# Inverse roots by logarithm and exponential, and a last layer norm that writes its result alone, in a two-block transformer kernel

## The chip, the core and the metric

One core of a Trainium2 chip runs the whole program. The metric is device microseconds of one execution; a run's number is one execution, and the median of several is compared. The engines are TensorE (matrix products into PSUM, PE in the profile), VectorE (DVE), ScalarE (ACT), GpSimd (POOL) and the queues that issue DMAs (SP above all). They run side by side and meet only at semaphores.

## The reference, cut to what matters

The input `x` of 512 tokens x 1024 passes through two blocks of two layers each. The change touches three kinds of norms in them.

```python
# first block, layer 1: grouped attention, 16 query heads, 4 key heads of width 64
qx = apply_axial_rope(rms_norm(heads(px[..., :nq], ATT_HEADS), q_g), cos, sin)
k = rms_norm(heads(k, KV_HEADS), k_g)            # x * rsqrt(mean(x*x) + 1e-6) * g
...
# second block, both layers l: differential attention, 8 heads of width 128
w = p[:, :, 0] - lambda_full * p[:, :, 1]        # two softmaxes
o = einsum('bhqk,bkhe->bqhe', w, v)
o = _rms(o, subln, 1e-5) * (1.0 - lambda_init)
...
x = _layernorm(ALPHA * x + merged @ w_out[l], ln1_g[l], ln1_b[l])
f = square(relu(x @ mlp_w1[l])) @ mlp_w2[l]
x = _layernorm(ALPHA * x + f, ln2_g[l], ln2_b[l])   # the last one is the output
```

## The kernel before

All activations stay in SBUF, transposed: 128 partitions of features, tokens along the free axis, eight tiles `X[:, k, :]`. Products are made at nearly fp32 precision by splitting each factor into a rounded high part and a low part (`Hh` and `Hl`, `Wh` and `Wl` and so on): each product is three matmuls (`mm3`, L1138 to L1140). The weights come as one stream of 512 KB blocks, two buffers deep. SP loads a block into `raw`, ACT rounds it to `Wh` (`next_weights`, L370), POOL makes `Wl` in four quarters (L259), and TensorE waits for these.

Each engine's program is written out by hand, one function per engine and stage, and the order of instructions in it is the order of execution. Engines wait on counting semaphores. `tiles.take` on TensorE waits until one of four PSUM banks is free, `tiles.look` on ACT and DVE waits until the next bank is filled, and `free(b)` on DVE hands it back. A bank that DVE frees late therefore stops TensorE four tiles further on.

The differential attention (`diff_act`, `diff_dve`, `diff_pe`) loops over eight heads in each of the two layers. Head `h` makes its scores in four parts of 128 queries. DVE takes the row maxima (`maxima`, L3017), ACT the exponentials (`exps`, L940), DVE combines the two softmaxes (`combine`), TensorE transposes the weights (`turned_weights`, L1735), ACT and DVE take their high and low parts (L953, L2009). In between stand projections for the next head (`take_raw`, L947, reads them). The norm of the output of head `h - 1` is woven into head `h`. TensorE sums the squares by column (`square_sums`), ACT takes the root (`roots`, L984), and DVE inverts it and spreads it to a diagonal matrix (`diag_of_roots`, L3083 and L3084). TensorE multiplies that by ones to have the factor on all partitions (`spread_roots`), and DVE scales the output (`scale_output`, L1975) and frees the bank. The root of the last head is taken after the loop.

The first attention (`attention_act`, `attention_dve`, `attention_pe`) loops over four groups of eight units. It needs a root for the keys and first queries (14 columns) and one for the second queries (8 columns). The two for group `g + 1` are taken in units 3 and 6 of group `g` (`root`, L765; `inverse_roots` on DVE, L2753), the first two ahead of the loop.

A function of ACT needs its table loaded. The loads (ACT_TABLE_LOAD) aren't written in the kernel: the build puts one ahead of an instruction whose function isn't in the loaded set, and ahead of that instruction's wait.

The layer norm ends with one pass over eight tiles (`layer_norm` on DVE, `shifted_layer_norm` on ACT): DVE subtracts the mean (L1969) and scales (L2147, into one of four buffers of `M`), ACT adds the bias twice, into `Hh` (L452) and into `X` (L454 or L456), and DVE makes `Hl` (L2151) once `Hh` is there. `Hh` and `Hl` are the factors of the next projection. After the last layer there is none: SP stores the tiles of `X`, and one more block of the weight stream is rounded and split.

Of the kernel before, what the change touches and what calls it, by code (L numbers as in the profile page):

```python
# [23 lines left out]
P = 128  # L24
# [40 lines left out]
class DiffCounts:  # L65


    def __init__(self):
        self.scored, self.exps_done, self.maxima_ready, self.combined = Count(), Count(), Count(), Count()
        self.high_done, self.low_ready, self.raw_done, self.turned_ready = Count(), Count(), Count(), Count()  # L70
        self.operands_ready, self.values_ready = Count(), Count()
        self.output_done, self.roots_done, self.diag_ready, self.scaled = Count(), Count(), Count(), Count()


# [64 lines left out]
def build(nc, a, out, n_blocks, extra):  # L139
    with ExitStack() as ctx:  # L140
# [3 lines left out]
        def sem(name):  # L144
            return ctx.enter_context(nc.semaphore(name))
# [51 lines left out]
        high_done, low_ready, raw_done, turned_ready = sem("high_done"), sem("low_ready"), sem("raw_done"), sem("turned_ready")  # L197
        operands_ready, values_ready = sem("operands_ready"), sem("values_ready")
        output_done, roots_done, diag_ready, scaled = sem("output_done"), sem("roots_done"), sem("diag_ready"), sem("scaled")
        keys_scaled = sem("keys_scaled")  # L200
        spread_done, squared = sem("spread_done"), sem("squared")
        block = ctx.enter_context(nc.Block())
        ada_read = []
# [120 lines left out]
def layer_norm_scratch(v):  # L324

    M, sc = v["M"], v["sc"]
    scaled = [M[:, i * SEQ:(i + 1) * SEQ] for i in range(4)]
    return scaled, [sc[:, at:at + 4] for at in (32, 36, 40, 56)], sc[:, 0:8]


# [21 lines left out]
def act_program(nc, block, v, n_blocks, extra):  # L352
# [5 lines left out]
    def _(act):  # L358
# [81 lines left out]
                for k in CENTRED[m]:  # L440
                    updated_squares(k, X_SEGS)

        def shifted_layer_norm(bcol, residual):

            scaled, (_, _, variance, _), residual_b = layer_norm_scratch(v)
            tiles.skip(1)
            act.wait_ge(for_act, wants.next())
            give(variance, ACT.Sqrt, 4, bias=sc[:, 61:62])
            for k in range(KT):
                act.wait_ge(for_act, wants.next())  # L450
                bias = v["lvec"][:, bcol + k:bcol + k + 1]
                act.activation(v["Hh"][:, k, X0:TOK], scaled[k % 4], ACT.Identity, bias=bias).then_inc(handed, 1)  # L452
                if residual:
                    last = act.activation(X[:, k, X0:TOK], scaled[k % 4], ACT.Identity, scale=ALPHA, bias=residual_b[:, k:k + 1])  # L454
                else:
                    last = act.activation(X[:, k, X0:TOK], scaled[k % 4], ACT.Identity, bias=bias)  # L456
                last.then_inc(v["x_final"], 1)
# [162 lines left out]
def second_act(act, v, tiles, used, used_centred, give, from_bank, loop, l, mlp, shifted_layer_norm, wants,  # L620
               next_weights, diff_counts):
    lvec, sc, psum = v["lvec"], v["sc"], v["psum"]

    def gate_from(b, i, m):
        at = LVEC["b_gate"] + i * KT + m
        from_bank(b, SEQ, ACT.Sigmoid, bias=lvec[:, at:at + 1])

    def gate(i, m):
        gate_from(used(), i, m)

    def high_sums(ms):

        act.wait_ge(v["for_act"], wants.next())
        for m in ms:
            act.activation(v["Gh"][:, m, X0:TOK], v["M"][:, m * SEQ:(m + 1) * SEQ], ACT.Copy).then_inc(v["high_done"], 1)

    def branch(i, paired, begun):

        for m in range(0, KT, 2):
            if i == 2 and m == 6:  # L640
                high_sums(OUT_ORDER[:2])
            if m or not begun:
                gate(i, m)
                gate(i, m + 1)
            if paired:
                used(2)
            else:
                used()
                used()

    kv, kv_sq, q_sq, _, _, _ = latent_scratch(v)
    act.wait_ge(v["layer_loaded"], 64 + 16 * l)

    def latent_queries(t):
        b = tiles.look(act)
        g = lvec[:, LVEC["mla_q"] + t:LVEC["mla_q"] + t + 1]
        act.activation(v["Gh"][:, 4 + t, X0:TOK], psum[:, b, :], ACT.Copy, scale=g)
        act.activation(q_sq[t], psum[:, b, :], ACT.Square).then_inc(v["handed"], 1)
        next_weights()

    for t in range(2):
        b = tiles.look(act)
        act.activation(kv[t], psum[:, b, :], ACT.Copy, scale=lvec[:, LVEC["mla_kv"] + t:LVEC["mla_kv"] + t + 1])
        act.activation(kv_sq[t], psum[:, b, :], ACT.Square).then_inc(v["handed"], 1)
        next_weights()
    used()
    from_bank(tiles.look(act), 4, ACT.Sqrt, scale=1.0 / 256, bias=sc[:, 60:61])
    latent_queries(0)
    tiles.skip(1)
    latent_queries(1)  # L670
    b = tiles.look(act)
    for j in range(2):
        give(psum[:, b, j:j + 1], ACT.Exp, 1)
    latent_queries(2)
    latent_act(act, v, tiles, from_bank, next_weights, gate_from, gate, diff_counts)
    branch(0, True, True)

    diff_act(act, v, tiles, next_weights, gate_from, diff_counts)
    branch(1, False, True)
    memory_act(act, v, tiles, next_weights, gate, diff_counts)  # L680
    branch(2, True, True)
    high_sums(OUT_ORDER[2:])
    for m in range(KT):
        used_centred(m)
    shifted_layer_norm(LVEC["ln1_b"], True)
    mlp(X_SEGS, centred=True)
    shifted_layer_norm(LVEC["ln2_b"], False)
    act.wait_ge(v["x_final"], 2 * KT + 2 * KT * l)


# [19 lines left out]
def attention_act(act, v, tiles, next_weights, counts):  # L710
# [51 lines left out]
    def root(n):  # L762

        b = tiles.look(act)
        act.activation(roots[:, 0:n], psum[:, b, 0:n], ACT.Sqrt, scale=1.0 / 64, bias=v["sc"][:, 60:61]).then_inc(v["roots_done"], 1)  # L765

    def high_keys():
        act.activation(Kh[:], k32, ACT.Copy).then_inc(v["high_done"], 1)
# [159 lines left out]
def diff_act(act, v, tiles, next_weights, gate_from, counts):  # L928
# [52 lines left out]
    def roots():  # L981

        b = tiles.look(act)
        act.activation(soft[:, 8:12], psum[:, b, 0:4], ACT.Sqrt, scale=1.0 / P, bias=v["sc"][:, 61:62]).then_inc(v["roots_done"], 1)  # L984

    def high_output(head):

# [961 lines left out]
def dve_program(nc, block, v, a, out):  # L1949
# [7 lines left out]
    def _(dve):  # L1957
# [158 lines left out]
                tt(S1[:], S1[:], sq, ALU.add)  # L2116
            give_back()

        def layer_norm(gcol, bcol, residual):

            x = lambda k: X[:, k, X0:TOK]
            T, (centre, shift, variance, root), residual_b = layer_norm_scratch(v)
            if residual:
                ts(residual_b, lvec[:, bcol:bcol + KT], ALPHA, ALU.mult)
            b = look()
            sums = sc[:, 24:32]
            both_sums(sums, b, 8)
            stt(shift, sums[:, 0:4], 1.0 / D, centre, ALU.mult, ALU.subtract)
            for_pe()
            tt(root, shift, shift, ALU.mult)  # L2130
            stt(variance, sums[:, 4:8], 1.0 / D, root, ALU.mult, ALU.subtract)
            ts(variance, variance, 0.0, ALU.max)
            free(b)
            for_act()
            do(dve.reciprocal(root, take(4)))
            for_pe()
            give_back()
            dve.wait_ge(v["spread_done"], spread.next())
            for k in range(KT + 1):
                if k == 0:  # L2140
                    for early in range(2):
                        tt(x(early), x(early), psum[:, 6, :], ALU.subtract)
                    dve.wait_ge(v["spread_done"], spread.next())
                elif 1 < k < KT:
                    tt(x(k), x(k), psum[:, 6, :], ALU.subtract)
                if k < KT:
                    dve.scalar_tensor_tensor(out=T[k % 4], in0=x(k), scalar=lvec[:, gcol + k:gcol + k + 1], in1=psum[:, 4, :],  # L2147
                                             op0=ALU.mult, op1=ALU.mult).then_inc(v["for_act"], 1)
                if k > 0:
                    dve.wait_ge(v["handed"], took.next())  # L2150
                    last = dve.scalar_tensor_tensor(out=Hl[:, k - 1, X0:TOK], in0=T[(k - 1) % 4], scalar=lvec[:, bcol + k - 1:bcol + k],  # L2151
                                                    in1=Hh[:, k - 1, X0:TOK].bitcast(F32), op0=ALU.add, op1=ALU.subtract)
                    if k < KT:
                        last.then_inc(v["for_pe"], 1)
                    else:
                        do(last)
                        for_pe()
# [400 lines left out]
        for l in range(2):  # L2558
# [120 lines left out]
            for m in range(KT):  # L2679
                add_gated(m, X_SEGS, None, followed=True)  # L2680
                centred_sums(m)
            layer_norm(LVEC["ln2_g"], LVEC["ln2_b"], False)
            dve.sem_inc(v["layer_used"], 1)


def attention_dve(dve, v, look, free, do, tt, tt_last, ts, stt, counts):
# [60 lines left out]
    def inverse_roots(g, t):  # L2747
# [2 lines left out]
        dve.wait_ge(v["roots_done"], counts.roots_done.next())  # L2750
        free(b)
        n = 14 if t == 0 else 8
        do(dve.reciprocal(roots[:, 0:n], roots[:, 0:n]))  # L2753
        ts(root_q[g % 2][t], roots[:, n - 8:n], 64 ** -0.5, ALU.mult)
        if t == 0:
            dve.tensor_tensor(diag, ident.unsqueeze(1).broadcast_to([P, 6, P]), roots[:, 0:6].unsqueeze(2).broadcast_to([P, 6, P]),
# [245 lines left out]
def diff_dve(dve, v, look, free, do, tt, tt_last, ts, stt, tables, neg_lam, gain, gate, for_pe, counts):  # L3002
# [75 lines left out]
    def diag_of_roots(b):  # L3078
# [1 line left out]
        dve.wait_ge(v["roots_done"], counts.roots_done.next())  # L3080
        free(b)
        roots = soft[:, 8:12]
        do(dve.reciprocal(roots, roots))  # L3083
        dve.tensor_tensor(diag, ident.unsqueeze(1).broadcast_to([P, 4, P]), roots.unsqueeze(2).broadcast_to([P, 4, P]),  # L3084
                          ALU.mult).then_inc(v["diag_ready"], 1)

# [350 lines left out]
```

## Time and profile before

| | us |
|---|---|
| median of 3 runs | 4242.63 (4242.52 to 4244.4) |
| profiled execution | 4246.66 |
| its span, first to last instruction | 4243.5 |
| TensorE busy | 3966.4 |
| DVE, ACT, POOL busy | 2086.4, 1499.5, 1648.3 |

The span is what the trace covers, and all times in the rows below count from its start. Busy times are sums over the program; which engine bounds a stage is seen only in that stage, by the wait that ends last.

### The profile page before, as it was taken

Reading aid. Unit: us, or ns where it says so; the run is one execution under the profiler, and the core shown is the slowest. Engines: PE = TensorE matmul, PEld = TensorE weight load, DVE = VectorE, ACT = ScalarE, POOL = GpSimd, SP = SyncE. Lnnn points to the kernel's source line nnn. Section 1 sums busy time; section 2 is a strip of 40 time slices with the busy share of each in tenths; the row PEclk is TensorE's granted clock in tenths of the full one; section 3 lists DMA queues with packets and bytes.
Section 4 is the critical chain, followed back from the end, with each engine's and each line's share of the span. In section 5 each row is a group of like instructions: output and inputs, shape, how many; then the busy total and the mean of one; then the engine's idle time right before and its main releaser. Section 6 shows DMA issues by size and latency. Waiting matters only on the chain.

```text
span 4243.5 us, 59624 instructions
## 1 busy us (share of the span) xinstructions
PE 3966.4 (93%) x20860; PEld 3355.4 (79%) x20860; DVE 2086.4 (49%) x3372; ACT 1499.5 (35%) x2428; POOL 1648.3 (39%) x2044
## 2 busy tenths in 40 slices
PE   6898988999988979999999999999989999999997
PEld 6787788999977767888676688788876767887886
DVE  5556655223347765235736723533367476235225
ACT  3222222111236543222645534322246455333223
POOL 1111123333321105566243345466532433555565
PEclk9899999999989989999999999999999999999998
DMA  5333211211110002322121122232221211322232
GB/s 185 125 125 125 90 50 50 65 59 62 62 45 26 25 8 95 99 94 95 50 73 52 50 85 95 74 99 94 94 70 36 80 50 55 99 90 80 95 98 90
DMA packets 92746, 328.30 MB, mean 77 GB/s; under 512 B 10240, under 2 KB 12544, under 8 KB 92544
## 3 DMA queue, kind: packets, MB, share of 16 engines
q1 hardware_dynamic: 90928, 323.61, 23.3%
q8 instruction: 137, 2.24, 0.2%
q10 hardware_dynamic: 1616, 1.90, 0.2%
q14 instruction: 65, 0.53, 0.0%
HBM read 323.38 MB, written 2.10 MB: 77 GB/s over the span
## 4 chain that ended last, share of the span: by engine, by line
issue 65%; POOL 35%; POOLq 1%
POOL Wl L259 35%; POOLq L254 0%; POOLq L256 0%; POOLq L259 0%; POOLq L140 0%; POOLq L253 0%; POOLq L3429 0%
## 5 line engine op out<-in xcount | busy, mean ns | idle before, releaser
L259 POOL TENSOR_TENSOR Wl<-raw,Wh 128x256 fp32r<-128x256 f32 x2040 | 1648.1, 838 | 2594.7 <-ACT Wh L370 2594.2
L370 ACT ACTIVATE Wh<-raw 128x1024 fp32r<-128x1024 f32 x510 | 540.0, 1059 | 1697.4 <-PE psum L1140 1662.6
L1138 PE MATMUL psum<-Hh,Wh 128*128 128x512 f32 (+1 forms) x2704 | 1034.4, 383 | 49.6 <-DVEq L2012 18.3
L1139 PE MATMUL psum<-Hl,Wh 128*128 128x512 f32 (+1 forms) x2704 | 1015.4, 376 | 0.0
L1140 PE MATMUL psum<-Hh,Wl 128*128 128x512 f32 (+1 forms) x2704 | 1014.6, 375 | 0.0
L1138 PE MATMUL psum<-Gh,Wh 128*128 128x512 f32 (+3 forms) x2032 | 750.9, 370 | 26.0 <-DVEq L2012 16.3
L1139 PE MATMUL psum<-Gl,Wh 128*128 128x512 f32 (+3 forms) x2032 | 744.6, 366 | 0.0
L1140 PE MATMUL psum<-Gh,Wl 128*128 128x512 f32 (+3 forms) x2032 | 744.4, 366 | 0.0
L1138 PEld LDWEIGHTS psum<-Hh,Wh 128*128 128x128 f32 x2704 | 518.9, 192 | 151.2 <-issue 49.8
L1140 PEld LDWEIGHTS psum<-Hh,Wl 128*128 128x128 f32 x2704 | 517.7, 191 | 71.4
L1139 PEld LDWEIGHTS psum<-Hl,Wh 128*128 128x128 f32 x2704 | 518.8, 192 | 68.5 <-issue 1.6
L1138 PEld LDWEIGHTS psum<-Gh,Wh 128*128 128x128 f32 (+1 forms) x2032 | 382.8, 188 | 86.6 <-DVEq L2012 22.2
L1140 PEld LDWEIGHTS psum<-Gh,Wl 128*128 128x128 f32 (+1 forms) x2032 | 382.6, 188 | 51.4 <-issue 0.2
L1139 PEld LDWEIGHTS psum<-Gl,Wh 128*128 128x128 f32 (+1 forms) x2032 | 383.0, 188 | 50.4 <-issue 0.9
L1969 DVE TENSOR_TENSOR hand<-hand 128x512 f32<-128x512 f32 (+1 forms) x160 | 111.7, 698 | 432.1 <-ACT hand L380 415.1
L2168 DVE SCALAR_TENSOR_TENSOR X<-psum,mod,X 128x256 f32<-128x256 f32 (+1 forms) x160 | 84.5, 549 | 367.7 <-PE psum L1140 366.7
L2164 DVE SCALAR_TENSOR_TENSOR X<-X,psum 128x512 f32<-128x512 f32 x64 | 44.0, 688 | 244.9 <-PE psum L1140 243.9
L2198 DVE TENSOR_TENSOR Gl<-hand,Gh 128x512 fp32r<-128x512 f32 (+1 forms) x160 | 155.4, 971 | 5.5
L1978 DVE CAST Gh<-hand 128x512 fp32r<-128x512 f32 (+1 forms) x160 | 117.7, 736 | 5.5
L1969 DVE TENSOR_TENSOR S<-psum,hand 128x512 f32<-128x512 f32 x32 | 22.1, 692 | 195.7 <-PE psum L1140 195.2
L940 ACT ACTIVATE stage<-psum,soft 128x512 f32<-128x512 f32 x128 | 86.5, 685 | 85.0 <-DVE soft L3017 84.9
L380 ACT ACTIVATE hand<-psum 128x512 f32<-128x512 f32 (+3 forms) x180 | 90.3, 525 | 13.5 <-DVEq L2015 9.6
(345 smaller groups left out, 4746.4 us busy)
## 6 DMA issues: line engine op xcount, KB each, us to landing
raw<-in_wstream SPq DMA_DIRECT2D x510, 512.0 KB, 3.5
stage<-in_ada SPq DMA_DIRECT2D x80, 512.0 KB, 4.3
M<-in_ada SPq DMA_DIRECT2D x16, 512.0 KB, 6.4
X<-in_xT SPq DMA_DIRECT2D x1, 2048.0 KB, 14.6
out<-X SPq DMA_DIRECT2D x8, 256.0 KB, 2.0
X<-in_ctxT SPq DMA_DIRECT2D x1, 1024.0 KB, 9.9
M<-in_memT ACTq DMA_DIRECT2D x1, 1024.0 KB, 5.5
M<-in_axial ACTq DMA_DIRECT2D x1, 512.0 KB, 3.6
```

What stands on the lines that cost most here:

```text
L259: pool.tensor_tensor(Wl[:, s, c], raw[:, s, c], Wh[:, s, c].bitcast(F32), ALU.subtract).then_inc(w_low, 1)
L370: act.activation(Wh[:, s], raw[:, s], ACT.Copy).then_inc(v["w_high"], 1)
L380: last = act.activation(hand[p, s, cols], one, func, **k)
L940: last = act.activation(stage[:, s, c * SEQ:(c + 1) * SEQ], psum[:, 4 + 2 * j + c, :], ACT.Exp, bias=soft[:, 4 * j + c:4 * j + c + 1], acc ...
L1138: pe.matmul(dst, a[0], b[0], start=first, stop=False)
L1139: pe.matmul(dst, a[0], b[1], start=False, stop=False)
L1140: return pe.matmul(dst, a[1], b[0], start=False, stop=last)
L1969: do(dve.tensor_tensor(dst, x, y, op))
L1978: do(dve.tensor_copy(dst, x))
L2164: last = dve.scalar_tensor_tensor(out=X[:, m, t0:t0 + n], in0=X[:, m, t0:t0 + n], scalar=1.0, in1=psum[:, b, 0:n], op0=ALU.mult, op1=ALU.add)
L2168: last = dve.scalar_tensor_tensor(out=X[:, m, lo:hi], in0=psum[:, b, lo - t0:hi - t0], scalar=mod[:, part, m, c:c + 1], in1=X[:, m, lo:hi] ...
L2198: do(dve.tensor_tensor(Gl[:, m, t0:t0 + w], r, Gh[:, m, t0:t0 + w].bitcast(F32), ALU.subtract))
```

## The change

Both attentions' roots change in the same way. Where ACT took a square root and DVE its reciprocal, ACT now takes a logarithm, waits for it, and takes the exponential of minus half of it; DVE uses the result as it is. And the last layer norm of the program (layer 1, `followed=False`) no longer makes `Hh` and `Hl`: ACT adds the bias once, into `X`, and DVE's scaled tiles have eight buffers instead of four.

```diff
@@ layer_norm_scratch
-    scaled = [M[:, i * SEQ:(i + 1) * SEQ] for i in range(4)]
+    scaled = [M[:, i * SEQ:(i + 1) * SEQ] for i in range(KT)]
@@ shifted_layer_norm (ACT)
                 bias = v["lvec"][:, bcol + k:bcol + k + 1]
+                if not followed:
+                    act.activation(X[:, k, X0:TOK], scaled[k], ACT.Identity, bias=bias).then_inc(v["x_final"], 1)
+                    continue
                 act.activation(v["Hh"][:, k, X0:TOK], scaled[k % 4], ACT.Identity, bias=bias).then_inc(handed, 1)
@@ attention_act, root
-        act.activation(roots[:, 0:n], psum[:, b, 0:n], ACT.Sqrt, scale=1.0 / 64, bias=v["sc"][:, 60:61]).then_inc(v["roots_done"], 1)
+        act.activation(roots[:, 0:n], psum[:, b, 0:n], ACT.Ln, scale=1.0 / 64, bias=v["sc"][:, 60:61]).then_inc(v["logs_done"], 1)
+        act.wait_ge(v["logs_done"], counts.logs_done.next())
+        act.activation(roots[:, 0:n], roots[:, 0:n], ACT.Exp, scale=-0.5).then_inc(v["roots_done"], 1)
@@ diff_act, roots: the same on soft[:, 8:12], scale=1.0 / P
@@ layer_norm (DVE)
-            for k in range(KT + 1):
+            for k in range(KT + followed):
...
-                    dve.scalar_tensor_tensor(out=T[k % 4], in0=x(k), scalar=lvec[:, gcol + k:gcol + k + 1], in1=psum[:, 4, :],
+                    dve.scalar_tensor_tensor(out=T[k % 4 if followed else k], in0=x(k), scalar=lvec[:, gcol + k:gcol + k + 1], in1=psum[:, 4, :],
...
-                if k > 0:
+                if k > 0 and followed:
@@ inverse_roots (DVE, first attention) and diag_of_roots (DVE, differential attention)
-        do(dve.reciprocal(roots[:, 0:n], roots[:, 0:n]))
...
-        do(dve.reciprocal(roots, roots))
```

What this does to the order of instructions is seen at three places. The first is ACT in a head of the differential attention, from the last exponentials ahead of the root to the first ones behind it (`soft` holds the roots, `stage` the exponentials). Before:

```order
L940 ACTIVATE stage,soft<-psum,soft 128x512 x4
L947 ACTIVATE X<-psum 128x2x256
L370 ACTIVATE Wh<-raw 128x1024
L984 ACT_TABLE_LOAD
L984 ACTIVATE soft<-psum,sc 128x4
L953 ACTIVATE Hh<-psum 128x4x128
L940 ACT_TABLE_LOAD
L940 ACTIVATE stage,soft<-psum,soft 128x512 x2
```

And now, at the same place of the changed program (its line numbers differ a little):

```order
L946 ACTIVATE stage,soft<-psum,soft 128x512 x4
L953 ACTIVATE X<-psum 128x2x256
L371 ACTIVATE Wh<-raw 128x1024
L990 ACT_TABLE_LOAD
L990 ACTIVATE soft<-psum,sc 128x4
L992 ACT_TABLE_LOAD
L992 ACTIVATE soft<-soft 128x4
L959 ACTIVATE Hh<-psum 128x4x128
L946 ACTIVATE stage,soft<-psum,soft 128x512 x2
```

There are two loads as before; the second one moved from ahead of the exponentials `stage` to ahead of the small exponential that makes the root, and `Hh` stands behind both. At the other roots it is the same, and the whole program has 87 loads instead of 82.

The second place is DVE in the same head, around the diagonal matrix. Before:

```order
L3029 SCALAR_TENSOR_TENSOR stage<-stage,soft 128x512
L3083 RECIPROCAL soft<-soft 128x4
L3084 TENSOR_TENSOR diag<-const,soft 128x512
L2009 TENSOR_TENSOR Hl<-psum,Hh 128x4x128
L3017 TENSOR_REDUCE soft<-psum 128x2
```

Now:

```order
L3036 SCALAR_TENSOR_TENSOR stage<-stage,soft 128x512
L3090 TENSOR_TENSOR diag<-const,soft 128x512
L2017 TENSOR_TENSOR Hl<-psum,Hh 128x4x128
L3024 TENSOR_REDUCE soft<-psum 128x2
L3032 RECIPROCAL soft<-soft 128x2
```

The reciprocal of the root is gone, and the diagonal waits for the root itself. The reciprocal at the end (128x2) is the next one of `combine`, as before; nothing else changed its place.

The third place is DVE at the end of the last layer norm, its last tiles. Before:

```order
L2147 SCALAR_TENSOR_TENSOR M<-X,lvec,psum 128x512
L2151 SCALAR_TENSOR_TENSOR Hl<-M,lvec,Hh 128x512
L1969 TENSOR_TENSOR X<-X,psum 128x512
L2147 SCALAR_TENSOR_TENSOR M<-X,lvec,psum 128x512
L2151 SCALAR_TENSOR_TENSOR Hl<-M,lvec,Hh 128x512 x2
```

Now:

```order
L1977 TENSOR_TENSOR X<-X,psum 128x512
L2155 SCALAR_TENSOR_TENSOR M<-X,lvec,psum 128x512
L1977 TENSOR_TENSOR X<-X,psum 128x512
L2155 SCALAR_TENSOR_TENSOR M<-X,lvec,psum 128x512
L141 UNCONDITIONAL_BRANCH
```

The low parts `Hl` are gone from between the tiles and behind the last one.

## Rows read from the trace of the kernel before

**Rows 1.** the page, part 1: busy us, share of the span, instructions
```profile
PE 3966.4 (93%) x20860; PEld 3355.4 (79%) x20860; DVE 2086.4 (49%) x3372; ACT 1499.5 (35%) x2428; POOL 1648.3 (39%) x2044
```

**Rows 2.** groups, ACT: xcount | busy us, mean ns | idle before
```profile
L984 ACT ACT_TABLE_LOAD x16 | 20.5, 1283 | 0.3
```

**Rows 3.** order of time, ACT, third head of layer 0: start, us
```profile
2321.75 1.28 ACT L984 ACT_TABLE_LOAD   x1
2323.04 0.27 ACT L984 ACTIVATE soft<-psum,sc 128x4 f32<-128x4 f32 x1
...
2323.82 1.28 ACT L940 ACT_TABLE_LOAD   x1
...
2326.25 0.69 ACT L940 ACTIVATE stage<-psum,soft 128x512 f32<-128x512 f32 x1 [1.15 <-DVE soft L3017]
...
2328.05 0.60 ACT L947 ACTIVATE X<-psum 128x512 f32<-128x512 f32 x1 [0.35 <-PE psum L1140]
```

**Rows 4.** order of time, DVE, the same head
```profile
2323.44 0.18 DVE L3083 RECIPROCAL soft<-soft 128x4 f32<-128x4 f32 x1 [2.99 <-ACT soft L984]
...
2328.78 0.17 DVE L3025 RECIPROCAL soft<-soft 128x2 f32<-128x2 f32 x1 [2.56 <-ACT X L947]
```

**Rows 5.** waits of the whole program, TensorE: us in total, times, longest
```profile
PE psum L1735 <- DVEq L2005: 16.1, 12, 1.3
```

**Rows 6.** order of time, ACT, last head of layer 0
```profile
2453.97 0.60 ACT L947 ACTIVATE X<-psum 128x512 f32<-128x512 f32 x1 [0.69 <-PE psum L1140]
```

**Rows 7.** order of time, ACT, start of the program
```profile
6.03 0.22 ACT L380 ACTIVATE hand<-vec 128x16 f32<-128x16 f32 x1
...
75.27 1.28 ACT L380 ACT_TABLE_LOAD   x1
76.56 1.12 ACT L380 ACTIVATE hand<-tab,sc 36x512 f32<-36x512 f32 x2
```

**Rows 8.** order of time, TensorE, first attention
```profile
1235.87 1.01 PE L1188 MATMUL psum<-hand,const 128*128 128x384 f32 x1 [1.94 <-DVE hand L2756]
...
1306.10 0.82 PE L1188 MATMUL psum<-hand,const 128*128 128x384 f32 x2
...
1338.69 0.45 PE L1494 MATMUL psum<-Kh,Qh 64*128 64x384 f32 x2 [2.10 <-DVE Ql L2781]
```

**Rows 9.** order of time, DVE, first attention
```profile
1301.77 0.24 DVE L2753 RECIPROCAL ada_sum<-ada_sum 128x14 f32<-128x14 f32 x1 [0.97 <-ACT ada_sum L765]
...
1305.26 0.69 DVE L2009 TENSOR_TENSOR Gl<-psum,Gh 128x512 fp32r<-128x512 f32 x1
...
1331.92 0.20 DVE L2753 RECIPROCAL ada_sum<-ada_sum 128x8 f32<-128x8 f32 x1 [0.17 <-DVE M L1969]
```

**Rows 10.** stretches: length, busy us by engine, granted clock, DMA share, GB/s
```profile
2271.00:2274.00 3.00, 3.00 (x16) 2.46 (x15) 2.87 (x7) 1.12 (x2) 0.00 (x0) 1.00 0.51 178
2459.10:2462.10 3.00, 3.00 (x8) 2.32 (x7) 2.90 (x7) 1.39 (x4) 0.00 (x0) 0.50 0.60 175
1339.50:1342.50 3.00, 3.00 (x17) 2.56 (x15) 2.73 (x5) 0.81 (x2) 0.00 (x0) 0.50 0.00 0
2098.00:2112.20 14.20, 12.70 (x62) 9.52 (x61) 12.02 (x21) 9.47 (x21) 2.83 (x4) 1.00 0.12 38
2112.20:2127.40 15.20, 13.61 (x59) 10.13 (x58) 12.76 (x24) 9.59 (x20) 2.80 (x4) 0.89 0.15 52
```

**Rows 11.** order of time, DVE, last layer norm
```profile
4235.75 0.75 DVE L2151 SCALAR_TENSOR_TENSOR Hl<-M,lvec,Hh 128x512 fp32r<-128x512 f32 x1
4236.41 0.68 DVE L1969 TENSOR_TENSOR X<-X,psum 128x512 f32<-128x512 f32 x1
```

**Rows 12.** order of time, ACT, last layer norm
```profile
4237.91 0.72 ACT L452 ACTIVATE Hh<-M,lvec 128x512 fp32r<-128x512 f32 x1 [0.71 <-DVE M L2147]
4238.54 0.71 ACT L456 ACTIVATE X<-M,lvec 128x512 f32<-128x512 f32 x1
```

**Rows 13.** order of time, POOL, end of the program
```profile
4240.41 2.76 POOL L259 TENSOR_TENSOR Wl<-raw,Wh 128x256 fp32r<-128x256 f32 x4 [19.83 <-ACT Wh L370]
```

More of the change, by code:

```diff
@@ L71, in __init__ @@
         self.operands_ready, self.values_ready = Count(), Count()
+        self.logs_done = Count()
         self.output_done, self.roots_done, self.diag_ready, self.scaled = Count(), Count(), Count(), Count()
@@ L199, in build @@
         output_done, roots_done, diag_ready, scaled = sem("output_done"), sem("roots_done"), sem("diag_ready"), sem("scaled")
-        keys_scaled = sem("keys_scaled")
+        keys_scaled, logs_done = sem("keys_scaled"), sem("logs_done")
         spread_done, squared = sem("spread_done"), sem("squared")
@@ L441, in used_centred, with shifted_layer_norm @@
                     updated_squares(k, X_SEGS)
-        def shifted_layer_norm(bcol, residual):
+        def shifted_layer_norm(bcol, residual, followed=True):
             scaled, (_, _, variance, _), residual_b = layer_norm_scratch(v)
@@ L686, in second_act @@
     mlp(X_SEGS, centred=True)
-    shifted_layer_norm(LVEC["ln2_b"], False)
+    shifted_layer_norm(LVEC["ln2_b"], False, followed=l == 0)
     act.wait_ge(v["x_final"], 2 * KT + 2 * KT * l)
@@ L983, in roots @@
         b = tiles.look(act)
-        act.activation(soft[:, 8:12], psum[:, b, 0:4], ACT.Sqrt, scale=1.0 / P, bias=v["sc"][:, 61:62]).then_inc(v["roots_done"], 1)
+        act.activation(soft[:, 8:12], psum[:, b, 0:4], ACT.Ln, scale=1.0 / P, bias=v["sc"][:, 61:62]).then_inc(v["logs_done"], 1)
+        act.wait_ge(v["logs_done"], counts.logs_done.next())
+        act.activation(soft[:, 8:12], soft[:, 8:12], ACT.Exp, scale=-0.5).then_inc(v["roots_done"], 1)
     def high_output(head):
@@ L2117, in add_centred_square, with layer_norm @@
             give_back()
-        def layer_norm(gcol, bcol, residual):
+        def layer_norm(gcol, bcol, residual, followed=True):
             x = lambda k: X[:, k, X0:TOK]
@@ L2681, in _ @@
                 centred_sums(m)
-            layer_norm(LVEC["ln2_g"], LVEC["ln2_b"], False)
+            layer_norm(LVEC["ln2_g"], LVEC["ln2_b"], False, followed=l == 0)
             dve.sem_inc(v["layer_used"], 1)
```

## The prediction

> **What bounds the kernel now.** I read the page first: TensorE is busy 93% of the span [rows 1], so a change on ACT or DVE counts only where TensorE stands still for it. I then went to the three places that the diff touches and read, in each, ACT, DVE and TensorE in order of time, asking of every wait which engine's row ends last before it.
>
> In a head of the differential attention the reader is to follow one line of work from ACT's root to TensorE. ACT loads a function table (1.28 us), takes the root (0.27), copies Hh and loads the table of the exponentials (1.28). It then still idles 1.15 us for DVE's maxima, so the second load costs nothing now [rows 3]. DVE, meanwhile, waits 2.99 us for the root [rows 4]. It makes the diagonal, the low parts of the weights and the row maxima. Only then do the exponentials start, at 2326.25 [rows 3]. ACT reads the next projection at 2328.05, after 0.35 us of idling for TensorE. DVE has waited 2.56 us for that read and goes on at 2328.78 [rows 4]. The line ends on TensorE: the transposes of L1735 wait 1.34 us each time, in 12 heads, for the bank that DVE frees at the end of this line [rows 5]. So the line from root to bank bounds 12 of the 14 heads that take a root inside the loop, with only those 0.35 us between it and TensorE's own pace.
>
> At the end of the program the bound is DVE: three operations for each of eight tiles. ACT, and behind it a last block of weights on POOL, end the span [rows 11 to 13].
>
> **The change, part by part: the roots.** There are 16 roots in the differential attention of both layers [rows 2] and 8 in the first attention. Each was one load and one square root on ACT and a reciprocal on DVE. It becomes a load, a logarithm, a second load and an exponential, and DVE's reciprocal goes. The order of instructions shows the second load directly ahead of the exponential, inside the line. In return the load ahead of the later exponentials goes, but that one lay in ACT's idle time [rows 3]. So a load isn't saved: it moves from a covered place to the path.
>
> The added piece is the gap of 0.02 before a load, the load of 1.283 [rows 2], 0.01, and an exponential of 128x4. No row has that one. The nearest is 0.22 us for 128x16 from SBUF [rows 7], and the square root's 0.27 with its bias operand is the other bound [rows 3]; I take 0.21. The wait between logarithm and exponential should cost nothing, because the load lies in it: at the start of the program the logarithm of 76.56 follows its load of 75.27 without a gap, although it waits for the exponential just ahead in the same way [rows 7]. Off goes the reciprocal with its gap, 0.18 + 0.03 [rows 4]. So DVE gets its root 1.52 - 0.21 = 1.31 us later.
>
> What reaches TensorE in the 12 heads is 1.31 less the 0.35 that ACT idles at 2328.05, or 0.96. Consecutive ACT rows overlap by about 0.1, as 4237.91 + 0.72 against 4238.54 shows [rows 12], so ACT had a little more room: I take 0.85. The bounds are 0.7, if DVE's work beside POOL gets shorter by a tenth or so when it moves, and 0.96. 12 x 0.85 = 10.2 us. In the last head of each layer the room is 0.69 instead of 0.35 [rows 6], so 2 x 0.5 = 1.0. The sixteenth and eighth roots, taken after the heads, reach TensorE only behind a projection, with more room than 1.31; I count nothing. Without that cover they would cost 2 x 1.3.
>
> In the first attention the first root stands alone: TensorE waits 1.94 us for the diagonal [rows 8], and 1.25 are added (1.52 less 0.24 for the wider reciprocal [rows 9] and its gap). In groups 1 to 3 the root on the keys delays DVE's row maxima and the low parts behind them. These free a bank at 1305.26 + 0.69 = 1305.95, and TensorE takes it at 1306.10 [rows 8, 9]. That is no room, so 3 x 1.2 = 3.6. The exponentials behind it lose a load that lay bare on ACT, but DVE and TensorE are still at this bank, and I count no gain. The second root of a group is ready long before DVE asks for it at 1331.92 (0.17 of gap, behind its own work [rows 9]); there the missing reciprocal gains 0.24 in a line that ends in TensorE's wait of 2.10 [rows 8]. That is so in two of the three groups; in the other one DVE waits for TensorE anyway: -0.5. Together 1.25 + 3.6 - 0.5 = 4.4 us.
>
> **The last layer norm.** Per tile DVE loses the low part, a step of 0.66 us (4235.75 to 4236.41 [rows 11]). Six of these stand ahead of the last scaled tile, 4.0, and the first of them had also waited for ACT, 0.15. Of ACT's two operations per tile the first goes, and with it the 0.63 us from 4237.91 to 4238.54 [rows 12]. Then the last block of weights follows as before [rows 13]. -4.8 us in all. Behind it stand only the stores of the tiles and this block, and both start earlier by as much.
>
> **The clock.** TensorE's waits grow, and the granted clock answers to waits. After the 1.34 us of today it stays at 1.00 (2.4 GHz), as in the stretch from 2271.0. In the last head, where two shorter waits stand close together, it falls to 0.50 (1.2 GHz, the stretch from 2459.1), and so it does after 2.10 in the first attention (the stretch from 1339.5) [rows 8, 10]. The waits of the 12 heads become 1.34 + 0.85 = 2.2 us, on the side of the waits after which it fell. What a fall costs is read from two heads of the rope attention: 14.2 us at 1.00, 15.2 with a mean of 0.89 [rows 10], so 1.0 us a head. Bounds: none of the 12, or all of them, 12 us. I take 7 of 12, since like waits were seen to end in both: 7.0 us.
>
> **The sum.** 10.2 + 1.0 + 4.4 - 4.8 = 10.8, and 7.0 for the clock: +17.8 us. It is made against the profiled execution, whose span of 4243.5 lies in 4246.66 us, 4.0 above the median of the runs. Nothing outside the span changes, so the median should go from 4242.63 to 4260.4.
>
> **A rule against it.** First the row: between the exponential and the logarithm at the start of the program stands a load of 1.28 us at 75.27 [rows 7], and the order of the changed program has a load ahead of both functions at every root. The Trainium skill (ScalarE: Activation LUTs, Table sets: the hidden batching unit) says that one set holds exp and ln, so that a logarithm followed by an exponential needs one load. By this rule no root would need a load at all, as the exponentials around it use the same set; the rival below gives the time. The row speaks against it here.
>
> **Rivals.**
> - *No loads between the two functions.* The logarithm would start where the load did, and the root be ready 1.28 us earlier and without the reciprocal's 0.21, less 0.21 for the exponential. In the heads this gains nothing: ACT reads the projection when TensorE has made it, at 2328.05 [rows 3]. With -0.5 from the second roots and -4.8 from the layer norm it gives 4237.3, not slower. Speaking for it: the rule; against: the order and the load at 75.27. 0.03.
> - *The delay stays on ACT and DVE.* DVE waits 2.56 us at 2328.78 [rows 4], and the 1.31 could vanish in that wait. Then only -4.8 would be left, 4237.8, not slower. It decides at 0.35 us: were ACT's idling at 2328.05 longer than the delay, nothing would pass. Against it: the read at 2328.05 stands behind the delayed exponentials on ACT itself, so DVE's wait moves along. 0.05.
> - *The delay without the clock.* The waits of 2.2 us stay without a fall, as those of 1.34 do: +10.8, 4253.4. 0.18.
> - *The clock falls in all 12 heads* and in new places of the first attention: +23 or more, 4266. 0.09.
> - *My forecast*, the delay and a fall in 3 to 11 of the heads: 4260.4, on its own 4255 to 4265. 0.65.
>
> **Range and chances.** From 4249 to 4267: below lies what the first two rivals give and the thin end of the third (0.7 for 0.85 in the heads), above part of the fourth. 0.2%, or 8.5 us, is about what a measurement of this kernel can tell from no change. The forecast, the fourth rival and most of the third are slower by more: 0.87. The first two and the rest of the third are within it, 0.10. Faster by more would need a gain in the attentions that I don't see, 0.03.
>
> **What would show it.** In the profile after: 16 loads ahead of logarithms and 16 ahead of exponentials of 128x4, none ahead of the long exponentials that follow; DVE's wait for the root near 4.3 us instead of 2.99; the wait of L1735 at 2.0 to 2.3 in 12 heads, and heads longer by 0.85 us at the full clock and by some 1.85 where it falls; in the last layer norm two DVE operations per tile and 4.8 us less from the first scaled tile to the end. I am wrong if the heads keep their length, or if the wait of L1735 grows and the heads don't.

## The result and the profile after

The changed kernel takes 4255.91 us (median of 9 runs, 4252.52 to 4259.95) against 4242.52 of before (9 runs). The ratio is 1.0031, with a 95% interval of 1.0023 to 1.0040, so it is slower by 9.8 to 17.0 us. The forecast was 4260.4, in a range from 4249 to 4267. The profiled execution took 4257.45 us, with a span of 4254.9; that span is 11.4 longer than the one of before.

The first part of the page after (busy us, share of the span, instructions) shows TensorE busy for 93% as before [rows 1]:

```profile
PE 3976.2 (93%) x20860; PEld 3364.2 (79%) x20860; DVE 2068.5 (49%) x3340; ACT 1502.6 (35%) x2449; POOL 1639.1 (39%) x2044
```

ACT has 21 instructions more in all and DVE 32 fewer [rows 1]. Neither engine's amount of work explains 13 us; the question is who waited. TensorE's waits after (us in total, times, longest):

```profile
PE psum L1743 <- DVEq L2013: 24.9, 12, 2.4
...
PE psum L1196 <- DVE Gl L2017: 5.5, 6, 1.1
...
PE psum L1196 <- DVE hand L2763: 3.2, 1, 3.2
...
PE psum L1743 <- DVE stage L3036: 2.9, 2, 1.5
```

The first row answers to [rows 5]: the wait for the bank that DVE frees grew from 16.1 to 24.9 us, the same 12 times, 2.08 us each (2.03 to 2.06 in eleven, 2.40 in one). The third is the first diagonal of the first attention, 1.94 before [rows 8]. The second row had 2.9 us in 3 times before. The fourth is the last head of each layer, where TensorE waits for DVE's last combination; before it was this row:

```profile
PE psum L1735 <- DVE stage L3029: 1.8, 2, 0.9
```

The reader is to see that no new kind of wait appeared at the roots of the differential attention; old ones became longer.

ACT in the third head of layer 0 after, in order of time, answers to [rows 3]:

```profile
2324.72 1.28 ACT L990 ACT_TABLE_LOAD   x1
2326.02 0.26 ACT L990 ACTIVATE soft<-psum,sc 128x4 f32<-128x4 f32 x1
2326.30 1.28 ACT L992 ACT_TABLE_LOAD   x1
2327.59 0.20 ACT L992 ACTIVATE soft<-soft 128x4 f32<-128x4 f32 x1
...
2330.39 0.69 ACT L946 ACTIVATE stage<-psum,soft 128x512 f32<-128x512 f32 x1 [2.10 <-DVE soft L3024]
...
2331.73 0.59 ACT L953 ACTIVATE X<-psum 128x512 f32<-128x512 f32 x1
```

The first load lies where it was. The second starts 0.02 after the logarithm ends and takes 1.28; the exponential stands 0.01 behind it and takes 0.20. So the wait that was written between the two functions costs nothing, and the load costs all of its time. The exponentials of the scores still wait for DVE's maxima (2.10 us), and behind them ACT reads the projection without idling: the 0.35 us that stood there before are used up. DVE in the same head answers to [rows 4]:

```profile
2327.93 0.69 DVE L3090 TENSOR_TENSOR diag<-const,soft 128x512 f32<-128x512 f32 x1 [3.86 <-ACT soft L992]
...
2332.45 0.17 DVE L3032 RECIPROCAL soft<-soft 128x2 f32<-128x2 f32 x1 [2.10 <-ACT X L953]
```

DVE waits 3.86 us for the root in this head, which ran at the half clock for a time, and 4.5 in the heads that kept the full one; it was 2.99. The diagonal takes 0.69 us.

What it did to a head shows in windows from one wait of L1743 to the next (length, busy us of PE, PEld, DVE, ACT and POOL, granted clock, DMA share, GB/s), and then in windows over both layers' loops, from a matmul of the first head to one of the last, the same two in every kernel:

```profile
3437.73:3470.31 32.58, 30.54 (x143) 22.92 (x143) 21.87 (x36) 18.54 (x38) 9.31 (x12) 0.95 0.16 49
3470.31:3502.45 32.14, 29.34 (x142) 21.69 (x142) 22.61 (x36) 18.67 (x38) 9.75 (x12) 1.00 0.15 50
2228.20:2458.54 230.34, 214.90 (x1049) 161.47 (x1048) 155.59 (x254) 132.86 (x256) 72.81 (x91) 0.98 0.16 52
3360.01:3591.92 231.91, 216.34 (x1055) 162.62 (x1054) 157.48 (x257) 133.71 (x260) 72.71 (x91) 0.98 0.16 52
```

The same windows before:

```profile
2302.05:2333.45 31.40, 29.27 (x142) 21.69 (x143) 22.92 (x37) 18.60 (x37) 10.22 (x12) 1.00 0.15 51
2227.03:2451.95 224.92, 211.06 (x1049) 157.79 (x1048) 161.33 (x262) 132.78 (x250) 77.54 (x92) 1.00 0.16 54
3352.12:3578.29 226.17, 212.34 (x1056) 158.94 (x1054) 162.87 (x265) 133.59 (x254) 77.50 (x92) 1.00 0.17 54
```

A head was 31.40 us long and is 32.14 at a clock of 1.00 and 32.58 at 0.95. The loops together went from 451.1 to 462.3 us, +11.2. The end of the program, DVE, ACT and POOL after, answers to [rows 11 to 13]:

```profile
4248.44 0.68 DVE L1977 TENSOR_TENSOR X<-X,psum 128x512 f32<-128x512 f32 x1
4249.16 0.75 DVE L2155 SCALAR_TENSOR_TENSOR M<-X,lvec,psum 128x512 f32<-128x512 f32 x1
...
4249.94 0.72 ACT L454 ACTIVATE X<-M,lvec 128x512 f32<-128x512 f32 x1 [0.66 <-DVE M L2155]
...
4251.82 2.76 POOL L260 TENSOR_TENSOR Wl<-raw,Wh 128x256 fp32r<-128x256 f32 x4 [14.83 <-ACT Wh L371]
```

One pair of operations on DVE and one on ACT follow each other per tile now. TensorE's last matmul ends 14.8 us ahead of the end of the span; it was 19.6. That is 4.8 us less.

### The profile page after: what moved, and what is told of

The parts are those of the page before. It is cut to its first block, busy times and chain, and to the rows that moved or that the text cites. A ratio compares the mean times of both kernels' runs of the same rounds, so it can differ in the third digit from the quotient of the medians.

```text
span 4254.9 us, 59612 instructions
## 1 busy us (share of the span) xinstructions
PE 3976.2 (93%) x20860; PEld 3364.2 (79%) x20860; DVE 2068.5 (49%) x3340; ACT 1502.6 (35%) x2449; POOL 1639.1 (39%) x2044
## 4 chain that ended last, share of the span: by engine, by line
issue 65%; POOL 34%; POOLq 1%
POOL Wl L260 34%; POOLq L255 0%; POOLq L257 0%; POOLq L260 0%; POOLq L141 0%; POOLq L254 0%; POOLq L3435 0%
## 5 line engine op out<-in xcount | busy, mean ns | idle before, releaser
L1977 DVE TENSOR_TENSOR hand<-hand 128x512 f32<-128x512 f32 (+1 forms) x160 | 112.2, 701 | 431.2 <-ACT hand L381 414.1
```

What stands on the lines that cost most here:

```text
L1977: do(dve.tensor_tensor(dst, x, y, op))
```

## The experiments

Eleven kernels ran. Loops is the length of the two windows above, head the usual length of one at the clock of 1.00; both are from the one profiled execution of each kernel, where the loops of before are 451.1 us. The ratio is to before, run on the same chip.

| | ratio to before, 95% | loops, us | head, us |
|---|---|---|---|
| changed kernel | 1.0031 (1.0023 to 1.0040) | 462.3 | 32.14 |
| e1 layer norm only | 0.9986 (0.9977 to 0.9995) | 451.4 | 31.42 |
| e2 second pass | 0.9991 (0.9982 to 1.0000) | 454.2 | 31.67 |
| e3 maxima ahead | 0.9992 (0.9983 to 1.0001) | 451.2 | 31.40 |
| e4 bank early | 0.9931 (0.9918 to 0.9945) | 431.6 | 30.04 |
| e5 diff roots only | 1.0038 (1.0024 to 1.0053) | 461.7 | 32.14 |
| e6 first attention roots only | 1.0008 (0.9998 to 1.0017) | 451.2 | 31.40 |
| e7 four copies | one run, 4241.77 us | 454.0 | 31.65 |
| e8 seven copies | one run, 4239.47 us | 454.2 | 31.65 |
| e9 changed, bank early | 0.9985 (0.9976 to 0.9994) | 446.4 | 31.20 |
| e10 changed, both early | 0.9946 (0.9932 to 0.9960) | 431.2 | 29.99 |
| e11 third load | one run, 4288.59 us | 484.3 | all at 0.95: 34.07 |

**e1: the layer norm's part alone.** The edit undoes both changes of the roots.

```diff
-        act.activation(soft[:, 8:12], psum[:, b, 0:4], ACT.Ln, ...).then_inc(v["logs_done"], 1)
-        act.wait_ge(v["logs_done"], counts.logs_done.next())
-        act.activation(soft[:, 8:12], soft[:, 8:12], ACT.Exp, scale=-0.5).then_inc(v["roots_done"], 1)
+        act.activation(soft[:, 8:12], psum[:, b, 0:4], ACT.Sqrt, ...).then_inc(v["roots_done"], 1)
...
+        do(dve.reciprocal(roots, roots))
```

> The layer norm's part alone, all roots as before. Theory A (the changed roots cost what the heads and the first attention got longer by; the layer norm gives 4.8 us back in full, since the end of the program bounds it): 4242.5 - 4.8 = 4237.7 us, heads of 31.4 us as before. Rival B (the end of the program only moved because everything before it did; the gain is hidden behind the last block of weights): 4242.5.

It took 4238.03 us, 2.1 to 9.8 faster than before, and the loops kept their length. Theory A holds: the last block of weights moves along with the layer norm and hides nothing.

**e5 and e6: the two sorts of roots apart.** Each keeps the new roots of one attention alone, and the old layer norm.

> Before, with the logarithm and exponential in the 16 roots of the differential attention alone. Theory A (heads longer by 0.72 us each, some more where the clock falls): 12 us more than before, 4254 us, and heads of 32.1 or 32.6 us. Rival B (much of what the changed kernel lost was lost in the first attention): 4248 us or less.

> Before, with the logarithm and exponential in the 8 roots of the first attention alone. Theory A (1.25 us for the first root, 0.9 in each of three groups, and what the clock adds): 4 us more than before, 4246.5 us; TensorE's wait for the first diagonal 3.2 us instead of 1.9, and three more waits of L1188 of about 0.9 us. Rival B (the clock falls at other places instead, so that nothing is left; the kernel with the maxima moved ahead had these roots and was only 1 us slower than the one with the layer norm alone): 4242.5 us with the same waits.

The differential attention's roots cost 16 us (10.2 to 22.5), a median of 4258.73, which is above the 4254 expected. The first attention's cost 1.9 by the medians (4244.79 against 4242.91), by the interval between -0.8 and +7.2: neither A's 4 nor B's 0 is excluded. The waits in e6 are as A has them, 3.2 us for the first diagonal and three new ones of 0.7 to 1.0.

**e2, e7, e8: a delay without a second load.** In e2 the square root is followed by a wait and a copy; in e7 and e8 four and seven copies stand ahead of the root.

```diff
e2:
-        act.activation(soft[:, 8:12], psum[:, b, 0:4], ACT.Sqrt, ...).then_inc(v["roots_done"], 1)
+        act.activation(soft[:, 8:12], psum[:, b, 0:4], ACT.Sqrt, ...).then_inc(v["logs_done"], 1)
+        act.wait_ge(v["logs_done"], counts.logs_done.next())
+        act.activation(soft[:, 8:12], soft[:, 8:12], ACT.Copy).then_inc(v["roots_done"], 1)
e7 (e8 with 7):
+        for i in range(4):
+            act.activation(soft[:, 12 + 4 * i:16 + 4 * i], psum[:, b, 0:4], ACT.Copy)
```

> The layer norm's part, and at all 24 roots the square root, then a wait for it and a second pass over the result (a copy, which needs no table), then DVE's reciprocal as before. So the added pass and its wait are there, the second load is not. Theory A (the load's new place is the cost; a pass of 0.2 us fits into the 0.35 us that ACT idles): heads within 0.1 us of 31.4, L1743's waits 1.3 us, 4238 us. Rival B (the wait for the first pass, or the second pass, is the cost): heads of 32.1 us and more, 4250 us or above.

> The layer norm's part, all roots as before, and on ACT four copies of 128x4 (into columns that nobody reads) ahead of each root of the differential attention: a delay of the root by about 4 x 0.16 = 0.64 us with no second load and no second wait. Theory A (any delay of the root reaches TensorE, less 0.45 us of room; and a root that comes 0.2 to 0.7 us later makes DVE's diagonal run beside POOL's last quarter of a block, as with the second pass, which costs some 0.3 us more): heads of 31.9 us. Rival B (only the load costs): heads of 31.4 us. Rival C (room of 0.45 and no contention): 31.6 us.

> The same with seven copies: a delay of about 7 x 0.16 = 1.12 us. Theory A: POOL's block is done by then and the diagonal takes 0.69 us instead of 0.83, so 1.12 - 0.14 - 0.45 = 0.53 and heads of 31.9 us, as long as with four copies; together with the 0.72 us of the second load's 1.31 one line with a slope of 1. Rival B (only the load costs): 31.4 us. Rival C (room of 0.45, no contention): 32.1 us.

All three have heads longer by some 0.25 us, and in none of their 12 heads does the clock fall. A's number for e2 (within 0.1) is wrong, and so is B's: a delay of the root by only 0.23 us already lengthened the head. The trace of e2 says why, DVE first and then POOL's four quarters of a block, in the third head:

```profile
2321.03 0.18 DVE L3091 RECIPROCAL soft<-soft 128x4 f32<-128x4 f32 x1 [3.24 <-ACT soft L992]
2321.24 1.29 DVE L3092 TENSOR_TENSOR diag<-const,soft 128x512 f32<-128x512 f32 x1
...
2319.16 2.82 POOL L260 TENSOR_TENSOR Wl<-raw,Wh 128x256 fp32r<-128x256 f32 x4 [7.81 <-ACT Wh L371]
```

The diagonal takes 1.29 us instead of 0.69. It starts at 2321.24, POOL's last quarter within 0.01 us of it; POOL's block ends at 2319.16 + 2.82 = 2321.98, and the diagonal 0.55 later. Before, DVE was there 0.25 us ahead of POOL's last quarter (the third row):

```profile
2323.65 0.83 DVE L3084 TENSOR_TENSOR diag<-const,soft 128x512 f32<-128x512 f32 x1
...
2321.81 3.28 POOL L259 TENSOR_TENSOR Wl<-raw,Wh 128x256 fp32r<-128x256 f32 x4 [7.79 <-ACT Wh L370]
...
2323.90 1.19 POOL L259 TENSOR_TENSOR Wl<-raw,Wh 128x256 fp32r<-128x256 f32 x1
```

There the diagonal took 0.83, POOL's last quarter 1.19 us where the others take 0.73 or 0.74, and POOL's block 3.28 us instead of 2.82. So one of the two is held while the other runs, and these two engines meet at more than their semaphores. The Trainium skill (SBUF — State Buffer, Who interferes with whom) says that a DVE instruction with two inputs in SBUF contends with a GpSimd instruction that reads SBUF, and that the order of issue decides which of the two is blocked. These rows agree: the diagonal was held where the quarter came within 0.01 us of it (1.29), the quarter where the diagonal was 0.25 ahead (1.19). In the changed kernel POOL's block is over at 2324.78 + 2.82 = 2327.60, before the diagonal starts at 2327.93:

```profile
2324.78 2.82 POOL L260 TENSOR_TENSOR Wl<-raw,Wh 128x256 fp32r<-128x256 f32 x4 [7.15 <-ACT Wh L371]
```

The copies of e7 and e8 came 0.05 us apart, not 0.16. They delayed the root by about 0.25 and 0.45 us, not 0.64 and 1.12. (e7, ACT's four copies and DVE's diagonal; e8, the diagonal.)

```profile
2323.48 0.36 ACT L989 ACTIVATE soft<-psum 128x4 f32<-128x4 f32 x4
...
2325.74 1.28 DVE L3090 TENSOR_TENSOR diag<-const,soft 128x512 f32<-128x512 f32 x1
```

```profile
2323.52 1.09 DVE L3090 TENSOR_TENSOR diag<-const,soft 128x512 f32<-128x512 f32 x1
```

Both diagonals end 0.55 us behind POOL's block, as in e2 (blocks of 2.82 and 2.83 us from 2323.66 and 2321.23 on), and so both heads are equally long, as A expected of them though with 31.9 us. A room of 0.45 without contention (C) would have left both at 31.40. Together with the 0.74 us after a delay of 1.31, these are two points on one line: what comes later at ACT's exponentials (0.70 in e2, e7 and e8, 1.16 in the changed kernel), less 0.45, is within 0.03 us what the head gets longer by. A load is not needed for it.

**e3: maxima ahead of the diagonal.** The changed kernel with one line of DVE moved.

```diff
+        maxima(4 * h + 2)
         if before:
             diag_of_roots(look())
         low_weights(0, look())
-        maxima(4 * h + 2)
```

> The changed kernel, with one edit on DVE: in each head of the differential attention the row maxima of the third part stand ahead of the diagonal instead of behind the diagonal and the low parts. The scores for it are there some 1 us before the root, so ACT's exponentials no longer wait for DVE behind the root. Theory A (the line from root to bank is what the second load made longer): the line is cut by DVE's 1.3 us between root and maxima, the heads go back to 31.4 us, the wait of L1743 to 1.3, and the time to about 4255.9 - 12 = 4244 us (what is left above 4237.7 is the first attention). Rival B (the heads got longer by something else, the clock or ACT's own work): heads stay at 32.1 to 32.6 us and the time at 4256.

The loops are back at 451.2 us and the wait of L1743 at 16.1. ACT in the third head shows it: the exponentials follow the small one and the copy without idling, where they waited 2.10 us.

```profile
2323.28 0.20 ACT L992 ACTIVATE soft<-soft 128x4 f32<-128x4 f32 x1
2323.39 0.58 ACT L959 ACTIVATE Hh<-psum 128x512 fp32r<-128x512 f32 x1
2323.86 0.68 ACT L946 ACTIVATE stage<-psum,soft 128x512 f32<-128x512 f32 x1
```

So it was the order on DVE, root, diagonal, maxima, exponentials, that carried the delay. The time, 4239.12, is 5 us below what A gave: the new roots of the first attention, which this kernel has and e1 has not, cost 1.1 us between the two medians and not the 6 that A left for them.

**e4: the bank early.** Old roots, the layer norm's part, and on DVE:

```diff
-        raw_taken(look())
         combine(4 * h + 2)
+        raw_taken(look())
+        if before:
+            scale_output(look())
         maxima(4 * h + 3)
-        if before:
-            spread_bank = look()
         weights_bank = look()
...
-        if before:
-            scale_output(spread_bank)
```

> Roots as before, the layer norm's part, and in each head DVE combines the third part ahead of waiting for ACT's read, and scales the output ahead of the fourth part's maxima, so that the bank that L1743 waits for is free 1.3 us or more earlier; DVE's amount of work is the same. Theory A (that bank sets the length of the head): the wait of 1.34 us goes in the 12 heads, and, with 0.4 us of it coming back in the next wait (DVE's last combination), 12 x 0.9 = 11 us: 4227 us. Rival B (TensorE's other waits or DVE's total work set the head): heads of 31.4 us, 4238 us.

4215.24 us, 23 to 35 us faster than before, more than A gave. DVE in a head, and behind it TensorE's row that waited 1.34 us before:

```profile
2322.80 0.17 DVE L3029 RECIPROCAL soft<-soft 128x2 f32<-128x2 f32 x1 [1.51 <-ACT stage L944]
...
2324.38 0.74 DVE L1979 SCALAR_TENSOR_TENSOR S<-S,sc,psum 128x512 f32<-128x512 f32 x1
2325.37 1.23 DVE L3021 TENSOR_REDUCE soft<-psum 128x2 f32<-128x1024 f32 x1 [0.24 <-PE psum L1730]
...
2327.01 0.27 PE L1739 MATMUL psum<-const,stage 128*128 128x128 f32 x1
```

The combination starts when its exponentials are ready instead of behind ACT's read, the output is scaled at 2324.38, and TensorE goes on at 2327.01 without a wait. Nothing came back: heads of 30.04 us, and the first head of each layer, which has the combination too, is shorter as well. The loops lost 19.5 us, 12 x 1.34 of it in the waits.

**e9 and e10: the changed kernel with these edits.**

> The changed kernel with the early bank (third part combined ahead of the wait for ACT's read, output scaled ahead of the fourth part's maxima). Theory A (a delay of the root costs only what is left after the room behind it): the third part's combination comes 1.2 us later than in the kernel with the early bank and the old roots, its bank is still free before TensorE asks, but DVE's fourth part is 0.9 us later and TensorE waits for it half a us: heads of 30.5 to 30.7 us instead of 30.04, and 4224 us. Rival B (each delay of the root costs 0.72 us wherever the bank stands): 30.8 us and 4228.

> The changed kernel with both edits on DVE, the early bank and the maxima ahead of the diagonal. Theory A (nothing is left on the line that waits for the root before ACT's exponentials): heads of 30.04 us as with the old roots, 4215 us and the 2 to 4 of the first attention: 4218. Rival B (DVE's order now holds up the spread of the root on TensorE): heads above 30.4 us, 4223 or more.

In e9 the delay is back, 1.16 us a head, twice what A gave and more than B's 0.72. It shows at another bank, TensorE's wait for the one that DVE frees behind the rotated part (10.3 us; 2.0 in 2 times in e4). The 0.45 us of room lay where ACT reads the projection, and in this order DVE's combination no longer stands behind that read. It waits for the exponentials, 1.51 us as in e4, so all of the 1.16 by which these come later reaches it:

```profile
PE psum L1146 <- DVE X L2017: 10.3, 12, 1.2
...
2327.26 0.17 DVE L3032 RECIPROCAL soft<-soft 128x2 f32<-128x2 f32 x1 [1.51 <-ACT stage L946]
```

With both edits it is gone: heads of 29.99 us and 431.2 us of loops, as in e4. The new roots cost nothing in the heads there, and 4218.69 against e4's 4215.24 leaves 3.5 us for the first attention, within the spread of either.

**e11: a third load.** The changed kernel with one more load and a square root ahead of each logarithm.

```diff
+        act.activation(soft[:, 12:16], psum[:, b, 0:4], ACT.Sqrt)
         act.activation(soft[:, 8:12], psum[:, b, 0:4], ACT.Ln, ...
```

> The changed kernel with one more load and a square root of 128x4 (into columns that nobody reads) ahead of each logarithm of the differential attention: the root comes another 1.55 us later. Theory A (slope 1): the wait of L1743 grows from 2.04 to 3.6 us and a head to 33.7 us at the full clock. Of the clock: with waits of 1.6 us no head lost it, with 2.04 about every second one, at 0.46 us a head; if longer waits lose it always, every head of the 12 shows a half-clock stretch and is 34.1 to 34.6 us long. Rival B (room elsewhere, or a clock that doesn't answer to these waits): heads below 33 us, or half-clock stretches in six heads or fewer.

The wait of L1744 (L1743 of the changed kernel) and one head:

```profile
PE psum L1744 <- DVEq L2014: 42.1, 12, 3.5
...
2342.69:2376.76 34.07, 30.56 (x143) 22.82 (x143) 21.87 (x36) 20.00 (x40) 9.32 (x12) 0.95 0.14 47
```

The wait grew from 2.04 to 3.51 us, about as A has it (3.6; the load and the square root came to 1.47 and not 1.55), and every whole head runs at a mean clock of 0.95 (one at 0.92) and takes 34.1 to 35.0 us. At 32.14 + 1.47 = 33.61 and the full clock it would be 0.5 less. So in these heads the clock answers to the length of the wait: behind waits of 1.6 us (e2) it never fell, behind those of 2.04 in six of 12 in the changed kernel and four of 12 in e5, behind those of 3.5 in all 12. Length isn't all of it. In the rope attention of before it fell in a head whose wait is 1.4 us, the stretch at 0.89 of [rows 10], and it didn't in others with such waits; what decides there stays open.

## Why the prediction held, step by step

- **Loads.** Right, by the row: ACT_TABLE_LOAD ahead of the logarithm and ahead of the exponential 16 times each, at 1.283 us, two in place of two, the second now on the line. The rule of the Trainium skill that stood against it (ScalarE: Activation LUTs, Table sets: the hidden batching unit), one set for both functions, would have left none there; the build didn't use such a set.
- **The 12 heads, 10.2 us.** Right in mechanism, a little large: the waits grew by 24.9 - 16.1 = 8.8. ACT's exponentials came 1.16 and not 1.31 later, since the diagonal no longer meets POOL's block (0.69 instead of 0.83 us), the gain that stood as the lower bound of 0.7. The room was 0.45, as taken.
- **The last head of each layer, 1.0 us.** Right: TensorE's wait there grew from 1.8 to 2.9 us in the two heads together, 1.1, and to 3.0 in e5. In e2, whose exponentials come only 0.70 later, it stayed at 1.8: a delay of 0.70 is about the room of 0.69. The windows of the loops end ahead of this wait, so their 11.2 us don't hold it.
- **The first attention, 4.4 us.** The first diagonal's 1.25 was right (1.94 to 3.19). The three waits at the second bank were 1.02, 0.63 and 0.98 instead of 1.2 each. By e6 the whole costs 1.9, between -0.8 and 7.2. The traces leave its size as open. From the first diagonal to a matmul behind the norm that follows the attention, the same matmuls take 397.1 us before and 402.8 after, but 400.4 in e1, which has the old roots; and the stretch behind, with no changed instruction, takes 594.0 before, 594.1 in e1 and 591.7 after. With the 1.25 ahead of the first diagonal that makes 1.2 us against e1 and 4.6 against before.
- **The layer norm, -4.8 us.** As forecast: 4.8 in the trace, 2.1 to 9.8 in e1.
- **The clock, 7.0 us.** The step that was most off in size. In the loops it took 11.2 - 8.8 = 2.4 us. The number of falls was nearly right (behind six of the 12 waits, not seven); each cost 0.44 to 0.46, not 1.0. A price read in the heads of the rope attention was carried to these heads, where a wait that follows takes up part of the slower work: TensorE's wait at the next head's first scores is 3.1 us in 5 heads after, 4.8 in 8 in e5, and was 6.9 in 12. It is missing in the heads behind a fall, and after in one head more.
- **What the sum leaves out.** 8.8 + 1.1 + 2.4 + 1.9 - 4.8 = 9.4, and 13.2 were measured (9.8 to 17.0), between the forecast and the rival without the clock (4253.4). So some luck is in the forecast: its terms came to 8.4 us less than the 17.8 it gave them, and 3.8 us that no term names gave part of that back. The three parts alone show where: by the medians e5 costs 15.8, e6 1.9 and e1 -4.3, together the 13.4 between the medians of the changed kernel and before. The rest therefore goes with the roots of the differential attention, as far as e5's interval of 10.2 to 22.5 can tell. Single executions can't pin it down, since they differ by as much where no instruction changed: TensorE reaches the place of the first diagonal 3.4 us earlier after than before. Some of the rest lies in stretches with no changed instruction, where the clock falls at other places. A stretch of 560 us near the end shows it, the same matmuls before, after and in e4:

```profile
3658.80:4217.12 558.32, 547.19 (x2536) 455.23 (x2535) 211.03 (x291) 169.26 (x239) 317.43 (x388) 0.99 0.29 92
```

```profile
3672.84:4233.43 560.59, 550.03 (x2536) 457.80 (x2535) 210.59 (x291) 169.14 (x239) 317.27 (x388) 0.98 0.28 92
```

```profile
3638.96:4199.46 560.50, 549.86 (x2536) 457.91 (x2535) 210.07 (x291) 169.29 (x239) 317.48 (x388) 0.98 0.28 92
```

2.3 us are lost there after, 2.7 in e5, and 2.2 in the faster e4 and in e10 and e11 too, but none in e1 (558.1 us), e2, e6 and e7, and 0.4 in e3 and e9, which have the new roots. So it doesn't go with the change itself; why the clock falls there in some executions, and whether this is the whole rest, stays open.

## What to carry to other kernels

A function that needs another table costs its load where it stands, so two functions in a row on a line that others wait for cost more than one function there and a load in idle time. A wait of 2.6 us is no cover for a delay if what ends it stands behind the delayed work itself; ask what the line crosses next and how much room is there. The cheapest repair was on another engine: two operations moved up in DVE's order freed a bank earlier and gave back more than the whole change moved (e4); with the new roots it took the maxima moved up as well (e10).

## What was not expected of the hardware

A delay of the root by 0.23 us became 0.70 at ACT's exponentials (and 0.25 in the head), because it moved a DVE operation with two SBUF inputs from 0.25 us ahead of a POOL operation to within 0.01 of its start (1.29 us instead of 0.83, and 0.69 with POOL silent). Small independent activations follow each other every 0.05 us, while one that waits for the one before starts 0.30 behind it. And in these heads the clock fell behind none, six and all of 12 waits of 1.6, 2.04 and 3.5 us, at 0.44 to 0.5 us each.
